# A decoder block on eight cores: two of the first weight loads are issued by ScalarE's queue instead of SyncE's

## The chip, the cores and the metric

The kernel runs on one Trainium2 chip, on 8 of its cores, as one program per core with no exchange between them. The metric is the device time in microseconds of the slowest of the eight cores. The three runs shown for the kernel before have a median of 337.37 us (337.19 to 337.39).

## What is computed

One hybrid decoder layer on 512 tokens of width 1024, in float32:

```
h = RMSNorm(x)
q, k, v, g_ret, u_val, u_gate, gate_a, gate_b = split(h @ w_in)
a = (silu(g_ret) * GroupNorm(retention(rotary(q), rotary(k), v))) @ w_ret_proj
b = silu(LayerNorm(causal_depthwise_conv31(u_val * sigmoid(u_gate)))) @ w_conv_proj + b_conv_proj
x = x + (sigmoid(gate_a) * a + sigmoid(gate_b) * b) @ w_out
x = x + PEER(RMSNorm(x))
out = RMSNorm(x)
```

PEER is a feed-forward part with 16384 experts: each token's query scores 2 x 128 keys in 8 heads, 16 experts per head are picked, and for each the row `u` of one table is dotted with the token, passed through gelu, multiplied by a gate and used as the weight of the row `v` of a second table.

## The kernel before, in words

**Split over the cores.** Each core owns 64 tokens (T) and computes everything of them. It also gets a window of 512 tokens (`xw`, its own 64 being the last) from which it makes the keys and values that its tokens look back on, and the conv's history. All weights are read by every core.

**Two stages of transfers.** In the first, 34 loads of weights of 1 MB each go through ten slots of SBUF, `wslot0` to `wslot9`, and a few more opened later. Each weight has a place in the list `LOADS` (load 0 is the query's two column blocks, loads 1 and 2 are the value half of the conv branch, "UV", loads 3 and 4 its gate half, "UG", load 5 the keys', "K", and so on) and a slot in `LOAD_SLOT`. In the second stage, 64 MB of rows of the expert table are gathered by indirect transfers that GpSimd issues at line 861, 1 MB each, into 8 slots of the tile `rows`. A slot is free again when TensorE has used its `v` half (line 652), so at most 8 gathers are under way. Each gather waits for indices that come out of the first stage.

**Queues.** Every engine runs its own list of instructions in order, and a transfer is started by the engine that issues it. SyncE issues nearly everything from memory (lines 359 to 381): the left half of the last x tile, `prm` (the parameters), the left half of load 0, the right half of load 0, loads 1 and 2, `thin_rope`, the three other x tiles, `cst`, load 3 and so on. A load into a slot that was used before waits first until TensorE has read the old weights (`load`, line 351 on). ScalarE issues one load at its start, the right half of the last x tile (line 714), and then waits for it. The profile calls SyncE's transfers q1, ScalarE's q10 and GpSimd's gathers q0.

**TensorE's order at the start**, written out by hand (the list `JOBS`, and the code after line 466): 4 filler matmuls on zeros (`warm`, line 466), the transposes of the last x tile (line 460), 9 more fillers, then the job Q (line 414, 32 matmuls in the trace, 16 for each half of load 0), a small broadcast job RB (line 479), then UV, whose first half needs load 1 and whose second half needs load 2 (line 414, 32 matmuls each), then the transposes of the three other x tiles, the rotary tables CS (line 486), UG (line 414, loads 3 and 4), K (line 496, load 5) and the rest of the first stage without a break of note. Q waits for the left half of load 0 on the semaphore `q_left_in`, and ahead of its second block on `w_in[0]`, which the right half of load 0 sets. UV waits for `w_in[1]` and then `w_in[2]`:

```
for part in range(parts):
    load = FIRST_LOAD[job] + part
    if job == "Q":
        pe.wait_ge(q_left_in, 16)
    else:
        weights_in(load)
```

VectorE scales the transposed x with `prm` (line 901), so it needs that load; later it works through the conv's 31 taps (line 959) and in the second stage through the dot products with the gathered rows (line 1194).

Of the kernel before, what the change touches and what calls it, by code (L numbers as in the profile page):

```python
# [23 lines left out]
D = 1024  # L24
# [110 lines left out]
def last_read(slot):  # L135

    return max((load for load, w in zip(LOADS, LOAD_SLOT) if w == slot), key=JOB_AT.get)
# [29 lines left out]
def build(nc, xw, weights, table, keys, consts, params, rowp, rope, out):  # L167
# [3 lines left out]
    def at(name, shape, kb, dt=F32):  # L171
        return nc.alloc_sbuf_tensor_at(name, shape, dt, offset=base + int(kb * KB))
# [24 lines left out]
    wslot = [at(f"wslot{w}", [P, 2 * DC * P], kb) for w, kb in enumerate(SLOT_KB)]  # L197
# [95 lines left out]
    def wide(ap):  # L293
        return ap.rearrange("p a b -> p (a b)")
# [5 lines left out]
    def sem(name):  # L300
        return ctx.enter_context(nc.semaphore(name))
# [6 lines left out]
    w_in = [sem(f"w_in{i}") for i in range(len(SLOT_KB))]  # L308
# [26 lines left out]
    def done(eng, job):  # L335

        eng.wait_ge(pe_done, JOB_AT[job] + 1)
# [11 lines left out]
    @block.sync  # L349
    def _(sp):  # L350
        def load(i):
            if LOAD_AFTER[i] is not None:
                done(sp, LOAD_AFTER[i])
            sp.dma_start(wslot[LOAD_SLOT[i]][:, :], weights[i]).then_inc(w_in[LOAD_SLOT[i]], 16)

        def load_x(tt):
            sp.dma_start(xr[:, tt, :], xw[tt * P:(tt + 1) * P, :]).then_inc(x_in[tt], 16)

        sp.dma_start(xr[:, WT - 1, 0:HD], xw[SEQ - P:SEQ, 0:HD]).then_inc(x_in[WT - 1], 16)
        sp.dma_start(prm[:, :], params).then_inc(prm_in, 16)  # L360
        sp.dma_start(wslot[0][:, 0:D], weights[0][:, 0:D]).then_inc(q_left_in, 16)
        sp.dma_start(wslot[0][:, D:], weights[0][:, D:]).then_inc(w_in[0], 16)
        load(1)
        load(2)
        sp.dma_start(thin_rope[:, :], rope).then_inc(rope_in, 16)
        for tt in range(WT - 1):
            load_x(tt)
        sp.dma_start(cst[:, P:], consts).then_inc(cst_in, 16)
        for i in range(3, 6):
            load(i)  # L370
        for i in range(6, FIRST_LOAD["RO"] + 2):
            load(i)
        sp.dma_start(thin_rows[:, :], rowp).then_inc(rowp_in, 16)
        for i in range(FIRST_LOAD["GB"], FIRST_LOAD["QT0"] + 2):
            load(i)
        done(sp, last_read(W_SLOTS - 1))
        sp.dma_start(wide(keyT[:, :, :]), keys).then_inc(key_in, 16)
        for i in range(FIRST_LOAD["QT1"], len(LOADS)):
            load(i)
        sp.wait_ge(fin_done, 1)  # L380
        sp.dma_start(out[:, 0:2 * P], x1[:, 0:2 * P]).then_inc(out_done, 16)
        sp.wait_ge(out_done, 16)
# [316 lines left out]
    def _(act):  # L699
# [10 lines left out]
        def squares(tt):  # L710
            act.wait_ge(x_in[tt], 16)
            act.activation(junk[:, :], xr[:, tt, :], ACT.Square, accum_out=ssq[:, tt:tt + 1]).then_inc(sq_done, 1)

        act.dma_start(xr[:, WT - 1, HD:], xw[SEQ - P:SEQ, HD:]).then_inc(x_right_in, 16)
        act.wait_ge(x_right_in, 16)
        squares(WT - 1)
        act.wait_ge(r2_done, 1)
# [625 lines left out]
```

## Time and profile before

| what | value |
|---|---|
| median of 3 runs | 337.37 us (337.19 to 337.39) |
| the profiled execution, device time | 337.38 us |
| its span, slowest core (core 2) | 335.6 us |
| spans of the eight cores | 331.5 to 335.6 us |
| TensorE busy | 267.5 us (80% of the span) |
| VectorE busy | 182.8 us (54%) |
| ScalarE, GpSimd busy | 56.3 and 75.1 us (17%, 22%) |
| moved by the transfers | 106.89 MB, mean 319 GB/s |
| chain that ended last, by engine | DMA 46%, PE 39%, DVE 8% |

The device time is 1.8 us more than the longest span: this much lies around the instructions. In the rows PE is TensorE, PEld its weight loads, DVE VectorE, ACT ScalarE, POOL GpSimd, SPq the issuing of SyncE and ACTq that of ScalarE. "PEclk" or "clock" is the granted TensorE clock as a share of full speed. The DMA share is the mean busy share of a core's 16 DMA engines.

### The profile page before, as it was taken

The numbers are of one execution on the slowest core, as the hardware profiler recorded it, in microseconds if no ns is written. First come the engines' busy times: TensorE is split into PE (matmuls) and PEld (weight loads), VectorE is DVE, ScalarE is ACT, GpSimd is POOL, SyncE is SP. The second block draws the span as 40 slices with busy tenths as digits, with TensorE's granted clock in tenths as the row PEclk, the third lists the DMA queues.
The fourth block names the chain that finished last, engine by engine and source line by source line (L and its number), as shares of the span: only waits on it lengthen the run. The fifth ranks groups of instructions, "written<-read, shape, count | busy, mean of one in ns | idle before, by whom it ended". The sixth has DMA issues, their size and how long they took to land.

```text
span 335.6 us, 4603 instructions; the slowest of 8 cores (331.5 to 335.6 us)
## 1 busy us (share of the span) xinstructions
PE 267.5 (80%) x1604; PEld 126.0 (38%) x1604; DVE 182.8 (54%) x694; ACT 56.3 (17%) x113; POOL 75.1 (22%) x98
## 2 busy tenths in 40 slices
PE   8999999999999984869586797567776685687763
PEld 6998443886356542213232132111311121121110
DVE  2232899953222582896547873697534434344453
ACT  3242122113500242220004000030000000000003
POOL 2000054000210071223322243323323322322400
PEclk9999999999999979676989797797987778958799
DMA  6999999999999999999999999999999999999951
GB/s 179 281 347 324 340 333 341 323 351 332 340 334 343 329 362 294 348 327 332 329 330 343 331 331 325 338 339 332 343 335 324 340 334 332 341 327 346 324 200 37
DMA packets 16066, 106.89 MB, mean 319 GB/s; under 512 B 1798, under 2 KB 2310, under 8 KB 3756
## 3 DMA queue, kind: packets, MB, share of 16 engines
q0 software_dynamic: 9504, 67.11, 59.5%
q1 hardware_dynamic: 6252, 39.10, 35.3%
q10 hardware_dynamic: 288, 0.39, 0.4%
q8 instruction: 13, 0.21, 0.3%
q14 instruction: 9, 0.07, 0.1%
HBM read 106.33 MB, written 0.26 MB: 318 GB/s over the span
## 4 chain that ended last, share of the span: by engine, by line
DMA 46%; PE 39%; DVE 8%; issue 2%; POOL 2%; ACT 1%; SPq 1%; DVEq 0%; ACTq 0%
DMA rows<-table,idx 41%; PE psum L426 10%; PE psum L652 6%; DVE rows L1194 5%; DMA wslot<-weights 4%; PE psum L522 4%; PE psum L496 4%; PE psum L414 3%; PE psum L441 3%; PE psum L643 3%; POOL rows L861 2%; PE psum L547 1%; PE psum L511 1%; DVE picked L1139 1%; PE psum L460 1%
## 5 line engine op out<-in xcount | busy, mean ns | idle before, releaser
L1194 DVE SCALAR_TENSOR_TENSOR rows<-rows,psum 128x1024 f32<-128x1024 f32 x64 | 78.1, 1221 | 71.8 <-DMA rows<-table,idx 67.5
L643 PE MATMUL psum<-hsplit,sel 64*128 64x512 f32 x256 | 50.7, 485 | 56.1 <-DVEq L889 56.1
L861 POOL DMA_INDIRECT rows<-table,idx x62 | 58.6, 945 | 153.1 <-PE psum L652 122.5
L652 PE MATMUL psum<-rows,wide_w 128*32 128x512 f32 x512 | 87.0, 811 | 1.1 <-DMA rows<-table,last_idx 0.7
L643 PEld LDWEIGHTS psum<-hsplit,sel 64*128 64x128 f32 x256 | 21.7, 206 | 100.5 <-DVEq L889 92.5
L803 ACT ACTIVATE ge<-dots 128x2 f32<-128x2 f32 (+1 forms) x34 | 6.9, 203 | 164.3 <-DVE rows L1194 164.2
L652 PEld LDWEIGHTS psum<-rows,wide_w 128*32 128x32 f32 x512 | 16.2, 133 | 46.4 <-issue 34.2
L959 DVE SCALAR_TENSOR_TENSOR cacc<-cpad,prm,cacc 128x64 f32<-128x64 f32 x120 | 30.2, 329 | 0.1
L414 PEld LDWEIGHTS psum<-xT,wslot 128*128 128x128 f32 x160 | 18.3, 192 | 1.1 <-issue 0.8
L414 PE MATMUL psum<-xT,wslot 128*128 128x96 f32 (+1 forms) x160 | 18.6, 275 | 0.1
L426 PE MATMUL psum<-wslot,hT 128*64 128x512 f32 (+1 forms) x96 | 18.0, 524 | 0.0
L426 PE MATMUL psum<-wslot,hnT 128*64 128x256 f32 x128 | 15.7, 397 | 0.1
L844 POOL TENSOR_TENSOR ktmp<-kraw,cs 128x512 f32<-128x512 f32 x4 | 5.2, 1318 | 43.2 <-ACT kraw L702 43.2
L1207 DVE TENSOR_TENSOR wide_w<-ge,gm 128x16 f32<-128x16 f32 (+1 forms) x34 | 6.4, 188 | 15.1 <-ACT ge L803 14.4
L522 PE MATMUL psum<-scm,xr 128*128 128x256 f32 x64 | 14.0, 379 | 0.0
L496 PE MATMUL psum<-xT,wslot 128*128 128x512 f32 x32 | 13.9, 594 | 0.0
L522 PEld LDWEIGHTS psum<-scm,xr 128*128 128x128 f32 x64 | 12.2, 190 | 1.7
L426 PEld LDWEIGHTS psum<-wslot,hnT 128*64 128x64 f32 x128 | 9.1, 143 | 8.2 <-issue 4.1
L854 POOL CAST sel<-pair 128x64 fp32r<-128x64 f32 x16 | 2.9, 237 | 36.6 <-issue 36.6
L1139 DVE SCALAR_TENSOR_TENSOR picked<-cst,pf,cande 128x54 bf16<-128x54 f32 (+1 forms) x56 | 10.7, 256 | 0.0
L426 PEld LDWEIGHTS psum<-wslot,hT 128*64 128x64 f32 x96 | 6.7, 137 | 9.2 <-issue 8.1
L466 PE MATMUL psum<-hs 128*128 128x256 f32 x26 | 7.9, 465 | 1.3 <-DVE hs L891 1.3
(186 smaller groups left out, 225.9 us busy)
## 6 DMA issues: line engine op xcount, KB each, us to landing
wslot<-weights SPq DMA_DIRECT2D x33, 1024.0 KB, 23.9
xr<-xw SPq DMA_DIRECT2D x3, 512.0 KB, 16.8
wslot<-weights SPq DMA_DIRECT2D x2, 512.0 KB, 7.0
keyT<-keys SPq DMA_DIRECT2D x1, 1024.0 KB, 15.9
rows<-table,idx POOLq DMA_INDIRECT x62, 18.4
xr<-xw SPq DMA_DIRECT2D x1, 256.0 KB, 4.1
xr<-xw ACTq DMA_DIRECT2D x1, 256.0 KB, 4.6
cst<-consts SPq DMA_DIRECT2D x1, 173.0 KB, 16.9
```

What stands on the lines that cost most here:

```text
L414: mm = pe.matmul(b[:, t * n:(t + 1) * n], w[:, c, :], rhs[:, c, :], start=(c == 0), stop=(c == DC - 1))
L426: mm = pe.matmul(b[half * T:(half + 1) * T, 0:n], lhs(c), w[:, q, half * n:(half + 1) * n], start=(c == 0), stop=(c == chunks - 1))
L441: mm = pe.matmul(b[half * T:(half + 1) * T, 0:2 * P], lhs(c), w[:, half * HD + piece * 2 * P:half * HD + (piece + 1) * 2 * P], start=(fres ...
L466: pe.matmul(psum[:, ACC, 0:H * T], hs[:, 0, 0:P], hs[:, 0, :], start=True, stop=True)
L496: mm = pe.matmul(b, w[:, c, :], xT[:, c, :], start=(c == 0), stop=(c == DC - 1))
L522: mm = pe.matmul(b[:, j * H * T:(j + 1) * H * T], xr[:, mt, c * P:(c + 1) * P], scm[:, mt, :], start=(mt == 0), stop=(mt == WT - 1))
L643: mm = pe.matmul(psum[:, BANK["BC", g][half], :], sel[tok, g % NT, :], hsplit[tok, part, :], start=(part == 0), stop=(part == 1))
L652: mm = pe.matmul(psum[q * 32:(q + 1) * 32, ACC, :], wide_w[:, g % Z_SLOTS, th, NT - 1 - n:NT - 1 - n + T // 2], rows[:, slot, 1, half * HD ...
L861: pool.indirect_dma_start(rows[:, g % G_SLOTS, :, :].rearrange("p a d -> p (a d)"), None, table, bass.IndirectOffsetOnAxis(idx[:, g // SNT ...
L959: ins = dve.scalar_tensor_tensor(cacc[:, ch, :], src, PR("dww", ch * TAPS + k), cacc[:, ch, :], ALU.mult, ALU.add)
L1139: n_k = step(dve.scalar_tensor_tensor(picked[:, k, 0:n], C("iota")[:, 0:n], pf[:, s, k:k + 1], cande[:, s, 0:n], ALU.is_equal, ALU.mult, a ...
L1194: dve.scalar_tensor_tensor(u, u, 1.0, psum[:, b:b + 2, :].rearrange("p b d -> p (b d)"), ALU.mult, ALU.mult, accum_out=dots[:, g:g + 1]).t ...
```

## The change

ScalarE issues two of the loads right behind its own first one, before it waits; SyncE no longer issues them. Load 2 keeps its slot and its semaphore. All that SyncE issues behind them moves up.

```diff
@@ SyncE
         sp.dma_start(xr[:, WT - 1, 0:HD], xw[SEQ - P:SEQ, 0:HD]).then_inc(x_in[WT - 1], 16)
         sp.dma_start(prm[:, :], params).then_inc(prm_in, 16)
         sp.dma_start(wslot[0][:, 0:D], weights[0][:, 0:D]).then_inc(q_left_in, 16)
-        sp.dma_start(wslot[0][:, D:], weights[0][:, D:]).then_inc(w_in[0], 16)
         load(1)
-        load(2)
         sp.dma_start(thin_rope[:, :], rope).then_inc(rope_in, 16)
         for tt in range(WT - 1):
             load_x(tt)
@@ ScalarE
         act.dma_start(xr[:, WT - 1, HD:], xw[SEQ - P:SEQ, HD:]).then_inc(x_right_in, 16)
+        act.dma_start(wslot[0][:, D:], weights[0][:, D:]).then_inc(w_in[0], 16)
+        act.dma_start(wslot[2][:, :], weights[2]).then_inc(w_in[2], 16)
         act.wait_ge(x_right_in, 16)
         squares(WT - 1)
```

## Rows read from the trace of the kernel before

**Rows 1.** Cores view: span and mean granted clock of some cores.
```profile
core 0: 335.5 us, clock 0.892
core 2: 335.6 us, clock 0.887
core 3: 333.2 us, clock 0.907
core 5: 334.0 us, clock 0.905
```

**Rows 2.** The page's strip of 40 slices: DMA busy tenths, and GB/s.
```profile
DMA  6999999999999999999999999999999999999951
GB/s 179 281 347 324 340 333 341 323 351 332 340 334 343 329 362 294 348 327 332 329 330 343 331 331 325 338 339 332 343 335 324 340 334 332 341 327 346 324 200 37
```

**Rows 3.** Chain that ended last, core 2, by time: start us, us, what.
```profile
3.22 15.08 DMA wslot<-weights
18.34 3.81 PE psum L414 x32
...
120.90 18.80 DMA rows<-table,idx
```

**Rows 4.** Timeline, core 2: start us, us, engine, line, count, idle before.
```profile
0.81 0.40 ACTq L714 DMA_DIRECT2D xr<-xw  x1
...
2.18 0.43 SPq L362 DMA_DIRECT2D wslot<-weights  x1
2.65 1.07 SPq L354 DMA_DIRECT2D wslot<-weights  x2
...
5.03 1.28 ACT L712 ACT_TABLE_LOAD   x1 [5.03 <-DMA xr<-xw]
...
6.82 4.07 PE L466 MATMUL psum<-hs 128*128 128x256 f32 x18
...
10.73 3.68 PE L414 MATMUL psum<-xT,wslot 128*128 128x64 f32 x32
...
14.52 7.63 PE L414 MATMUL psum<-xT,wslot 128*128 128x96 f32 x64
```

**Rows 5.** DMA view, core 2, issues at 2.2, 2.7 and 3.3 us: us to landing.
```profile
wslot<-weights SPq DMA_DIRECT2D x1, 512.0 KB, 7.8
...
wslot<-weights SPq DMA_DIRECT2D x1, 1024.0 KB, 10.8
...
wslot<-weights SPq DMA_DIRECT2D x1, 1024.0 KB, 15.1
```

**Rows 6.** DMA view, core 2, 2.4 to 4.6 us: queues, packets, MB, share.
```profile
q1 hardware_dynamic: 242, 0.38, 68.3%
q10 hardware_dynamic: 139, 0.26, 35.2%
```

**Rows 7.** Windows view: length, busy us of each engine, PEclk, DMA share, GB/s (core 3).
```profile
30.00:34.00 4.00, 4.00 (x29) 4.00 (x29) 0.00 (x0) 0.00 (x0) 0.00 (x0) 0.73 1.00 340
```

**Rows 8.** Timeline, UG's 64 matmuls on core 0 and on core 3.
```profile
26.38 7.38 PE L414 MATMUL psum<-xT,wslot 128*128 128x96 f32 x64
...
28.27 8.98 PE L414 MATMUL psum<-xT,wslot 128*128 128x96 f32 x64 [1.07 <-DMA wslot<-weights]
```

**Rows 9.** Timeline: K's first matmuls and first gather's issue, core 2, then core 3.
```profile
33.87 6.63 PE L496 MATMUL psum<-xT,wslot 128*128 128x512 f32 x15
116.98 1.13 POOL L861 DMA_INDIRECT rows<-table,idx  x1 [23.63 <-DVE idx L1159]
...
37.10 3.20 PE L496 MATMUL psum<-xT,wslot 128*128 128x512 f32 x7
120.19 1.13 POOL L861 DMA_INDIRECT rows<-table,idx  x1 [23.64 <-DVE idx L1159]
```

**Rows 10.** DMA view, core 2: 120 to 121 us, then q1 from 120.7 to 131 us.
```profile
q0 software_dynamic: 2, 0.02, 6.9%
...
q1 hardware_dynamic: 88, 0.58, 14.6%
```

**Rows 11.** DMA view, core 2: the weight load issued at 106 us, us to landing.
```profile
wslot<-weights SPq DMA_DIRECT2D x1, 1024.0 KB, 24.5
```

**Rows 12.** Windows view, core 3, at the turn from weights to gathers (columns as in rows 7).
```profile
120.00:122.00 2.00, 1.12 (x4) 0.20 (x2) 1.80 (x14) 0.98 (x2) 1.54 (x2) 1.00 0.68 270
122.00:124.00 2.00, 1.97 (x14) 0.99 (x16) 1.86 (x17) 1.11 (x2) 1.47 (x2) 1.00 0.94 217
```

**Rows 13.** Windows view, core 2: 3 to 4 us, and 5 to 10 us (columns as in rows 7).
```profile
3.00:4.00 1.00, 1.00 (x4) 0.73 (x4) 0.00 (x0) 0.00 (x0) 0.00 (x0) 1.00 0.98 337
5.00:10.00 5.00, 4.95 (x24) 4.58 (x24) 1.99 (x5) 4.88 (x7) 0.00 (x0) 1.00 0.99 251
```

## The prediction, made before the changed kernel was run

> **What bounds the kernel now.** I read four views in this order. The cores view says who counts: cores 0 and 2 end last, at 335.5 and 335.6 us [rows 1]. The strip says what is full: after the first two slices the DMA engines are busy in nine tenths or more of every slice, at some 330 GB/s, until the last two [rows 2]. So the end is set by bytes, unless something starves the transfers. The chain of waits starts with 15 us of weight load, turns to TensorE at 18.34 us, stays there for nearly all of the first stage, and enters the gathers at 120.9 us [rows 3]. The timeline of the first microseconds shows how tight TensorE's start is: the fillers end at 10.9 us, Q runs from 10.7, UV from 14.5 [rows 4], and the chain has UV's second half start when its weights land [rows 3].
>
> Where each load lands, on core 2 [rows 4, 5]: right half of load 0 at 2.2 + 7.8 = 10.0 us; load 1 at 2.65 + 10.8 = 13.5; load 2 at 3.2 + 15.1 = 18.3. TensorE needs load 1 at 14.5 and load 2 when half of UV is done, at 14.5 + 3.8 = 18.3. In the order before, each weight lands just ahead of, or at, its use.
>
> **The change part by part.**
>
> *Issuing.* SyncE loses two issues, 0.43 us and about 0.54 us (half of 1.07) [rows 4]. What it issues behind them joins a line that is already some 15 us long [rows 5], so starting 1 us earlier buys nothing by itself: 0. ScalarE gains the same two, from 1.2 to about 2.1 us. Its next act, the wait for the x tile, ends at 5.03 us [rows 4]: 0 as well, with 2.9 us of cover. No semaphore, slot or wait is added.
>
> *Order of arrival.* This is what the change really alters. While both queues had work, q1 and q10 moved 0.38 and 0.26 MB side by side [rows 6]; neither stands behind the other. Now the left half of load 0 and load 1 are on q1 behind `prm` (256 + 78 + 512 + 1024 = 1870 KB with the x half), and the right half and load 2 are on q10 (256 + 512 + 1024 = 1792 KB). The two lines are equally long, so they end together, when the same 3.66 MB as before are in: at 18.3 us, the time at which load 2 landed [rows 5]. Load 1 was there at 13.5 and now comes with or after load 2. The bounds for its landing are 13.5 (q1 served first) and 18.3; I take 18.3, as rows 6 show sharing. The left half of load 0 and `prm` come later too, by up to 5 us if q10's larger packets alternate one to one with q1's, but then Q (3.7 us of work) still ends before load 1 is in.
>
> By the Trainium skill, page "DMA: Bandwidth & Descriptors", section on queues, rings and completion order, each DMA engine goes round robin between the queues that have work; rows 6 agree as far as they reach. By that rule alone load 1 would land as I take it, at 18.3 us.
>
> *TensorE's delay.* UV starts at 18.3 instead of 14.5. Its second half no longer waits, so what moves is one half of UV: 3.8 us the 32 matmuls behind 18.34 us [rows 3]. Bounds 0 and 3.8; taken 3.7, as 18.34 + 3.81 = 22.15 becomes about 25.9.
>
> *The clock.* TensorE now stands still for some 3.5 us, in one gap or two. Core 3 shows what even 1.07 us of standing does: the same 64 matmuls of UG take 8.98 us instead of 7.38 [rows 8], and the granted clock of the stretch behind is 0.73, a mix of the levels 1.2 and 2.4 GHz [rows 7]. That is 1.6 us. Bounds 0 and about 3.2 (both Q and UV slow); taken 1.6. In sum TensorE is 5.3 us late at the end of UV on cores 0 and 2. On core 3 it is less: there UG waited for its own weights and ran slow, and 1.07 + 1.6 us of that go. Its delay is at most 5.3 - 2.7 = 2.6 us.
>
> *Down to the gathers.* From K on nothing takes up slack: K starts at 33.87 on core 2 and the first gather is issued at 116.98, 83.11 later; on core 3 these are 37.10 and 120.19, 83.09 later [rows 9]. So the first gather moves by all of the delay: to 122.3 on core 2, to 122.8 at most on core 3.
>
> *What the gathers lose.* Gathered rows begin to flow 3.7 us after the issue, at 120.7; 0.58 MB of weights are still to come then, 1.7 us at 333 GB/s [rows 10]. If the gathers come 5.3 us later, the average DMA engine runs dry for 5.3 - 1.7 = 3.6 us. That is the upper bound. The lower bound is 0: the load issued at 106.0 lands only at 130.5 [rows 11], so at least one engine, on which everything waits, still has weights long after the others. Two facts place the value between them. Core 3 already issues its first gather 3.2 us later than core 2, shows a hole at 120 to 124 us (270 and 217 GB/s for 333, about 1.1 us worth) [rows 12], and still ends 2.4 us earlier [rows 1, 9]. So up to 120.2 us a later first gather costs the end nothing that can be seen. The rest, from 120.2 to 122.3, is 2.1 us; the lagging engine's own weights cover part. I take 1.4 us. From the first gather on there is nothing that gives it back: the transfers are full to the end [rows 2].
>
> *Sum.* 0 (issuing) + 1.4 (dry time out of a delay of 3.7 + 1.6). Core 2's span goes from 335.6 to 337.0, core 3's from 333.2 to at most 335.8 (all of its delay), so core 2 or 0 still ends last. With the 1.8 us around the span: 338.8 us. The profiled execution (337.38) is at the median of the runs (337.37), so nothing is corrected.
>
> **The rivals.**
>
> *A. The delay is covered: no change, 337.4 us (337.0 to 338.0).* Either load 1 comes soon enough, or the lagging engine hides all of the later gathers. For it: core 3 and core 5 (334.0) end before cores 0 and 2 though late [rows 1]; row 11's 130.5 us. Against: between 120.7 and 130.5 that engine shares its time with gathers. If they take half of it, its weights alone are done in about 5 us, near 125.6, and the gathers would flow from 126.0, so its cover is used up. It decides for this side if the first gather comes before about 120.5 us. This includes that the change doesn't act: if q1 were served first, load 1 lands at 13.5 and all stays. Rows 6 speak against that.
>
> The same page's section that issuing engines are not separate DMA queues says that spreading issues saves only the sequencer's time. Taken by itself this rule gives this rival: 1 us of issuing behind a full line, and 337.4 us.
>
> *B. Faster, 336.1 us.* The start is badly used: from 5 to 10 us, with q1 alone at work, the engines are busy but move 251 GB/s; with both queues at 3 to 4 us they move 337 [rows 13]. If two queues keep the higher rate over those 5 us, the same 1.26 MB take 3.7 us. All weights, load 1 too, are in 1.3 us earlier, TensorE's delay shrinks with them, and as the lagging engine was never idle the end comes 1.3 us earlier. For it: the rates. Against: the slow microseconds are those of the weights that all cores read, and they may be slow on any queue; and it needs rival A's cover in full. It decides only if the weight stage is ahead by more than the gathers lose.
>
> *C. Slower by the whole dry time, 341.0 us.* 335.6 + 3.6 + 1.8: no engine covers anything, because with the others dry the lagging engine catches up. Against: core 3's free 3.2 us.
>
> **How the numbers follow.** About 0.2% (0.67 us) is what a measurement of this kernel can tell from no change. My forecast (338.1 to 340) has 0.40, C (340 to 341.5) 0.14, A 0.28, B 0.18. So slower 0.54, the same 0.28, faster 0.18. The time is the forecast's, 338.8. The range must leave out no more than 0.2: it goes down to 336.4, leaving out half of B, and up to 341.0, leaving out half of C. The forecast's own range is 338.1 to 340.
>
> **What would show it.** Right: load 1 landing at 17 to 19 us and load 2 at 18.3 or before; UV's 64 matmuls starting near 18.3 with a wait on weights of 2.5 to 3.7 us ahead of them or split with Q; a granted clock under 1.00 between 14 and 24 us and UV longer than 7.6 us; K starting near 39 us and the first gather near 122 on core 2, cores closer together than now; a hole in GB/s at 122 to 126 us. Wrong: K at 34 us (no delay: rival A by order); gather at 122 without a later end (A by cover); over 300 GB/s between 5 and 10 us and weights landing a microsecond earlier throughout (B). If the last TensorE-bound step (K to first gather) is not 83.1 us any more, my transport of the delay is wrong.

## The result, and the profile after

The changed kernel is slower: 342.92 us against 337.35 us (medians of 10 runs each, taken side by side), ratio 1.0161 with a 95% interval of 1.0135 to 1.0187, or 5.6 us. The forecast had the sign and not the size: 338.8 us, with 341.0 as its upper end. The profiled execution took 341.92 us.

The cores view of it. Every core is now at 336 us or above; the slowest is core 4, and core 2, which the prediction followed, went from 335.6 [rows 1] to 339.2.

```profile
core 2: 339.2 us, clock 0.881
core 3: 336.2 us, clock 0.884
core 4: 340.1 us, clock 0.855
```

The page's strip, for the slowest core, against [rows 2]: two thin places that weren't there, 287 and 236 GB/s and then 308, 227 and 308.

```profile
GB/s 200 264 347 331 325 333 324 338 328 348 335 287 236 321 308 227 308 345 328 336 336 336 335 323 341 335 326 325 335 340 339 338 329 333 343 334 337 312 334 68
```

The timeline of core 2, against [rows 4] (line 412 is line 414 of before):

```profile
1.24 0.46 ACTq L713 DMA_DIRECT2D wslot<-weights  x1
1.73 0.45 ACTq L714 DMA_DIRECT2D wslot<-weights  x1
...
6.24 4.05 PE L464 MATMUL psum<-hs 128*128 128x256 f32 x18
...
13.94 7.06 PE L412 MATMUL psum<-xT,wslot 128*128 128x64 f32 x32 [3.66 <-DMA wslot<-weights]
...
20.80 0.74 PE L477 MATMUL psum<-rdiag,ones 128*128 128x128 f32 x2
...
21.33 9.70 PE L412 MATMUL psum<-xT,wslot 128*128 128x96 f32 x64
...
35.49 7.38 PE L412 MATMUL psum<-xT,wslot 128*128 128x96 f32 x64
...
42.71 2.77 PE L494 MATMUL psum<-xT,wslot 128*128 128x512 f32 x6
```

Q waits 3.66 us for weights, starts 3.2 us later than before and takes 7.06 us where it took 3.68. UV starts at 21.3 us, 6.8 us late, and takes 9.70 us. K starts at 42.71 us, 8.84 us late.

The DMA view of core 2, issues at 1.24 and 1.73 us (ScalarE) and at 1.71 and 2.18 us (SyncE), us to landing, against [rows 5]:

```profile
wslot<-weights ACTq DMA_DIRECT2D x1, 512.0 KB, 6.2
...
wslot<-weights ACTq DMA_DIRECT2D x1, 1024.0 KB, 13.4
...
wslot<-weights SPq DMA_DIRECT2D x1, 512.0 KB, 12.1
wslot<-weights SPq DMA_DIRECT2D x1, 1024.0 KB, 15.9
```

So the right half lands at 7.4 us, the left half at 13.8, load 2 at 15.1 and load 1 at 18.1. The left half, needed first, comes 6.4 us after the right one. The windows view of core 2 (length, busy us of each engine, clock, DMA share, GB/s) shows the clock and, further on, where the transfers run dry:

```profile
14.00:26.00 12.00, 12.00 (x57) 12.00 (x57) 1.88 (x4) 3.45 (x6) 0.00 (x0) 0.50 1.01 323
...
100.00:104.00 4.00, 4.00 (x27) 1.73 (x24) 1.12 (x2) 0.00 (x0) 2.19 (x13) 1.00 0.51 186
...
120.00:124.00 4.00, 3.72 (x37) 2.55 (x38) 3.21 (x21) 1.82 (x3) 0.00 (x0) 1.00 1.00 324
124.00:128.00 4.00, 3.09 (x23) 1.57 (x20) 2.61 (x20) 1.36 (x3) 1.89 (x2) 1.00 0.34 143
128.00:132.00 4.00, 4.00 (x20) 1.67 (x18) 3.86 (x30) 2.49 (x4) 3.09 (x4) 0.60 0.69 238
```

The granted clock is 0.50, the level of 1.2 GHz, over all of 14 to 26 us. The gap at 124 to 132 us holds 8 x 333 - 4 x (143 + 238) = 1140 KB less than at the usual rate, 3.4 us worth. It lies between the last weights and the first gathered rows, which wait for the first gather's issue:

```profile
125.81 1.14 POOL L861 DMA_INDIRECT rows<-table,idx  x1 [23.63 <-DVE idx L1159]
```

It is issued 8.83 us later than in [rows 9], and still 83.10 us behind K's start.

### The profile page after: what moved, and what is told of

Its sections match the earlier page's. It is cut to its first block, busy times and chain, and to the rows that moved or that the text cites. A ratio compares the mean times of both kernels' runs of the same rounds, so it can differ in the third digit from the quotient of the medians.

```text
span 340.1 us, 4603 instructions; the slowest of 8 cores (336.2 to 340.1 us)
## 1 busy us (share of the span) xinstructions
PE 274.2 (81%) x1604; PEld 135.7 (40%) x1604; DVE 183.2 (54%) x694; ACT 56.4 (17%) x113; POOL 75.5 (22%) x98
## 4 chain that ended last, share of the span: by engine, by line
PE 46%; DMA 35%; DVE 11%; issue 3%; ACT 2%; POOL 1%; POOLq 0%; SPq 0%; DVEq 0%; ACTq 0%
DMA rows<-table,idx 27%; PE psum L424 11%; PE psum L412 7%; PE psum L650 6%; DVE rows L1194 6%; DMA rows<-table,last_idx 5%; PE psum L520 4%; PE psum L494 4%; DMA wslot<-weights 4%; PE psum L641 3%; PE psum L439 3%; DVE picked L1139 2%; PE psum L545 1%; PE psum L509 1%; PE psum L458 1%
## 5 line engine op out<-in xcount | busy, mean ns | idle before, releaser
L641 PE MATMUL psum<-hsplit,sel 64*128 64x512 f32 x256 | 55.0, 528 | 48.1 <-DVEq L889 46.5
L650 PE MATMUL psum<-rows,wide_w 128*32 128x512 f32 x512 | 81.9, 767 | 1.9 <-DMA rows<-table,last_idx 1.6
L641 PEld LDWEIGHTS psum<-hsplit,sel 64*128 64x128 f32 x256 | 24.7, 229 | 89.7 <-DVEq L889 73.5
L412 PE MATMUL psum<-xT,wslot 128*128 128x96 f32 (+1 forms) x160 | 24.0, 325 | 3.9 <-DMA wslot<-weights 3.9
L412 PEld LDWEIGHTS psum<-xT,wslot 128*128 128x128 f32 x160 | 23.8, 241 | 5.0 <-issue 5.0
L1207 DVE TENSOR_TENSOR wide_w<-ge,gm 128x16 f32<-128x16 f32 (+1 forms) x34 | 6.4, 187 | 15.5 <-ACT ge L803 15.1
L494 PE MATMUL psum<-xT,wslot 128*128 128x512 f32 x32 | 13.9, 593 | 0.0
L494 PEld LDWEIGHTS psum<-xT,wslot 128*128 128x128 f32 x32 | 6.0, 190 | 7.2 <-issue 7.2
## 6 DMA issues: line engine op xcount, KB each, us to landing
wslot<-weights SPq DMA_DIRECT2D x1, 512.0 KB, 12.3
```

The lines of the kernel that those rows point to most:

```text
L412: mm = pe.matmul(b[:, t * n:(t + 1) * n], w[:, c, :], rhs[:, c, :], start=(c == 0), stop=(c == DC - 1))
L494: mm = pe.matmul(b, w[:, c, :], xT[:, c, :], start=(c == 0), stop=(c == DC - 1))
L641: mm = pe.matmul(psum[:, BANK["BC", g][half], :], sel[tok, g % NT, :], hsplit[tok, part, :], start=(part == 0), stop=(part == 1))
L650: mm = pe.matmul(psum[q * 32:(q + 1) * 32, ACC, :], wide_w[:, g % Z_SLOTS, th, NT - 1 - n:NT - 1 - n + T // 2], rows[:, slot, 1, half * HD ...
```

## The experiments

All ratios are to the kernel before, run on the same chip in the same job, with 95% intervals. Landings and starts are those of core 2 unless said otherwise.

**1. Only the right half moves.**

```diff
@@ against the changed kernel
         load(1)
+        load(2)
-        act.dma_start(wslot[2][:, :], weights[2]).then_inc(w_in[2], 16)
```

> Only the right half of load 0 goes to ScalarE's queue; load 2 stays on SyncE's behind load 1. Theory of order (each DMA engine takes packets of q1 and q10 in turn, so a load is as late as its own queue's packets plus an equal number of the other's): q10 holds 8 packets per engine, which pass beside prm's, so the left half lands near 10 us (7.9 before, 13.8 in the changed kernel), load 1 at 13.5, load 2 at 18.3. Q starts at 10.7 to 11, K on core 2 near 34, first gather near 117, time within 0.3% of before. Rival (any load on a second queue costs by itself): slower by a good part of the 1.6%.

Measured: 0.9983 (0.9964 to 1.0001). The left half lands at 1.7 + 9.3 = 11.0 us; Q starts on its heels and runs at full clock. The DMA view of the left half's issue, and the timeline (line 413: Q, then UV):

```profile
wslot<-weights SPq DMA_DIRECT2D x1, 512.0 KB, 9.3
```

```profile
11.11 3.76 PE L413 MATMUL psum<-xT,wslot 128*128 128x64 f32 x32
14.98 7.38 PE L413 MATMUL psum<-xT,wslot 128*128 128x96 f32 x64
```

So one more load on the second queue costs nothing that can be seen here. K starts at 34.3 us.

**2. Only load 2 moves.**

```diff
@@ against the changed kernel
+        sp.dma_start(wslot[0][:, D:], weights[0][:, D:]).then_inc(w_in[0], 16)
-        act.dma_start(wslot[0][:, D:], weights[0][:, D:]).then_inc(w_in[0], 16)
```

> Only load 2 goes to ScalarE's queue; the right half stays on SyncE's. Theory of order: load 2's 8 KB packets pass beside prm's, so load 2 lands first of all weights (near 10 us), prm near 8 to 10, the left half near 12, the right half near 13.5, load 1 near 18. Q starts near 12, TensorE idles about 3 us before load 1; granted clock 0.50 for a while. K is 4 to 8 us later than before; time 0.7 to 1.5% over before. Rival (only both moves together are harmful): within 0.3% of before.

Measured: 1.0092 (1.0065 to 1.0119). Load 2 now lands at 1.2 + 10.3 = 11.5 us, the left half at 1.7 + 11.8 = 13.5 and load 1 at 18.1. The DMA view of the first two, and the timeline of Q and UV:

```profile
wslot<-weights ACTq DMA_DIRECT2D x1, 1024.0 KB, 10.3
...
wslot<-weights SPq DMA_DIRECT2D x1, 512.0 KB, 11.8
```

```profile
13.69 7.06 PE L413 MATMUL psum<-xT,wslot 128*128 128x64 f32 x32 [3.04 <-DMA wslot<-weights]
21.08 8.55 PE L413 MATMUL psum<-xT,wslot 128*128 128x96 f32 x64
```

Load 2 is the harmful half of the change. The loss is less than in the changed kernel. On four cores the left half came by 12.0 us, and K started there at 38.5 to 40.4 us, against 41.3 to 42.4 on the other four.

**3. The changed kernel with TensorE kept busy.**

```diff
-WARM = (4, 9)
+WARM = (4, 17)
```

> The changed kernel with 17 fillers in place of 9 after the first transposes, so that TensorE is busy until the left half lands. Theory of the clock: Q then takes 3.7 us and not 7.1, UV 7.4 and not 9.7, and UV starts at 18.1 where load 1 lands. K near 37.5 on core 2 (42.7 in the changed kernel, 33.9 before), first gather near 120.5, time 0 to 0.5% over before. Rival (what costs is the order of the transfers, the clock is incidental): as slow as the changed kernel, 1.6% over before.

Measured: 1.0017 (1.0001 to 1.0034). The order in which the transfers are issued is that of the changed kernel; nine tenths of the loss is gone. The timeline of core 0 (line 464 the fillers, 412 Q, 477 RB):

```profile
7.11 7.53 PE L464 MATMUL psum<-hs 128*128 128x256 f32 x34
14.73 3.76 PE L412 MATMUL psum<-xT,wslot 128*128 128x64 f32 x32
18.32 0.44 PE L477 MATMUL psum<-rdiag,ones 128*128 128x128 f32 x2
```

Q still starts late, behind the fillers or at the left half's landing, but the granted clock is 1.00 on every core from 10 to 30 us. On core 0 Q takes 3.76 us and UV 7.28, and K starts at 37.5 us in the mean of the cores (42.1 in the changed kernel). On core 2 the fillers took 9.0 us and held Q up until 16.5, so that K started there at 39.3 us and not near 37.5.

**4. The kernel before with an artificial delay.** 8, 14, 20 or 22 fillers between RB and UV; all transfers as before, full clock throughout.

```diff
@@ against the kernel before
+        warm(20)
         columns("UV", 2, xT[:, :, SEQ - CW:], CW)
```

> The kernel before with 8 fillers (3.6 us) between RB and UV. If the end depends only on how late TensorE is, as with 17 fillers in the changed kernel: K near 37.5, first gather near 120.6, 0 to 0.4% over before. If every microsecond of TensorE's delay beyond the 1.7 us of left-over weights counts in full: 0.6%.

> The kernel before with 14 fillers (6.3 us) between RB and UV: the middle of the curve. 3.7 us of delay cost 0.17%, some 9 us cost 1.25 to 1.6%. If there is a free stretch and then every microsecond counts, K near 40 and first gather near 123 give 0.6 to 0.9%; if the loss grows in proportion from zero: 0.9 to 1.1%.

> The kernel before, with 20 fillers (9.1 us) between RB and UV; all transfers on the queues of before. If the end depends only on how late TensorE is: K near 43 and first gather near 126 as in the changed kernel, the same two holes in GB/s (100 to 108 us, 124 to 132 us), and 1.4 to 1.8% over before. If half of the loss came from the transfers being interleaved on two queues: 0.7% or less.

> The kernel before with 22 fillers (10 us) between RB and UV, so that K starts near 42.2 on all cores, the changed kernel's mean. If the delay of TensorE is the whole cause, the ratio is that of the changed kernel within the intervals, 1.4 to 1.7%; if the two queues cost something beside it, it stays at 1.2 to 1.3%.

> The changed kernel itself, on the same chip as the one with 22 fillers. 1.6% over before; equal to the fillers' kernel if the delay is the whole cause, 0.3 to 0.4% above it if not.

The last is the changed kernel itself beside the 22 fillers. With the other runs put in, ordered by the first gather's issue (mean of the eight cores, from the first row of line 861 on each):

| kernel | first gather, us | ratio to before |
|---|---|---|
| right half only (1) | 117.6 | 0.9983 (0.9964 to 1.0001) |
| before | 118.2 | 1 |
| 8 fillers | 119.7 | 1.0011 (0.9996 to 1.0025) |
| load 2 late (6) | 119.9 | 1.0021 (1.0000 to 1.0042) |
| changed, 17 fillers (3) | 120.6 | 1.0017 (1.0001 to 1.0034) |
| 14 fillers | 122.3 | 1.0069 (1.0051 to 1.0087) |
| three loads on q10 (7) | 122.7 | 1.0070 (1.0043 to 1.0097) |
| load 2 only (2) | 123.8 | 1.0092 (1.0065 to 1.0119) |
| 20 fillers | 124.8 | 1.0125 (1.0101 to 1.0150) |
| loads exchanged (5) | 125.2 | 1.0165 (1.0143 to 1.0187) |
| changed | 125.2 | 1.0161 (1.0135 to 1.0187) |
| 22 fillers | 125.4 | 1.0167 (1.0142 to 1.0193) |
| changed, again | 125.5 | 1.0163 (1.0133 to 1.0193) |

Up to some 120 us the end hardly moves. From 120.6 to 125.4 us, 4.8 us of delay, it moves by 1.50% or 5.1 us: one for one, as closely as intervals of 0.2 to 0.3% (up to 1 us) can tell. The 22 fillers cost what the changed kernel costs, with every load on the queue of before. So the delay of TensorE is the whole cause within these intervals, and what the interleaving costs beside it, if anything, is under some 0.4%. With 22 fillers, core 2's transfers run dry in the same place, from 124 us on:

```profile
120.00:124.00 4.00, 4.00 (x37) 2.59 (x35) 3.10 (x21) 1.14 (x2) 0.00 (x0) 1.00 0.98 330
124.00:128.00 4.00, 3.09 (x15) 1.51 (x16) 3.30 (x27) 1.89 (x5) 2.60 (x3) 0.92 0.43 111
```

The 20 fillers came out somewhat below their forecast of 1.4 to 1.8%, and their first gather 1.2 us before the 126 us expected.

**5. The changed kernel with loads 1 and 2 exchanged.**

```diff
@@ against the changed kernel
-        load(1)
+        load(2)
-        act.dma_start(wslot[2][:, :], weights[2]).then_inc(w_in[2], 16)
+        act.dma_start(wslot[1][:, :], weights[1]).then_inc(w_in[1], 16)
```

> The changed kernel with loads 1 and 2 exchanged: load 1 on ScalarE's queue, load 2 on SyncE's, so that load 1 lands near 15 and load 2 near 18. If the late left half (13.8 us) with the half clock behind it sets TensorE's delay, load 1's own lateness was hidden: Q still 7.1 us long, UV from 21 us, K near 42.5, time 1.3 to 1.8% over before. If load 1's landing at 18 us is the cause, as the prediction had it: K near 39 or earlier and 0.8% or less.

Measured: 1.0165 (1.0143 to 1.0187), no better than the changed kernel. Load 1 lands at 1.7 + 12.3 = 14.0 us instead of 18.1, and it doesn't help, as Q ends at 20.9. The DMA view of load 1 and the left half, and Q's row in the timeline:

```profile
wslot<-weights ACTq DMA_DIRECT2D x1, 1024.0 KB, 12.3
wslot<-weights SPq DMA_DIRECT2D x1, 512.0 KB, 11.9
```

```profile
13.79 7.06 PE L412 MATMUL psum<-xT,wslot 128*128 128x64 f32 x32 [3.05 <-DMA wslot<-weights]
```

This is the experiment against my own step: load 1's lateness, on which the prediction rested, is hidden behind a slow Q.

**6. Load 2 on ScalarE's queue, but issued behind the square root** (at 7.7 us on core 2, 10.9 on core 5, instead of 1.7).

```diff
@@ against the changed kernel
-        act.dma_start(wslot[2][:, :], weights[2]).then_inc(w_in[2], 16)
         act.wait_ge(x_right_in, 16)
...
         act.activation(rst3, r2[:, WT - 1:WT], ACT.Sqrt).then_inc(rt3_done, 1)
+        act.dma_start(wslot[2][:, :], weights[2]).then_inc(w_in[2], 16)
```

> Both loads on ScalarE's queue, but load 2 only behind its square root at 9 us, so that it can't pass the left half. Theory of order: left half near 11 us, Q from 11 at full clock (3.7 us), load 1's and load 2's packets alternate and both land at 17 to 18. UV starts near 17.5 after an idle of 2 to 3 us; K near 37 with full clock or 39 with a stretch at 0.5; 0.1 to 0.7% over before, well under the changed kernel. This is the course that the prediction described. Rival (load 2 on q10 costs wherever it stands): 1.3% or more.

Measured: 1.0021 (1.0000 to 1.0042). Both loads are on the second queue and nearly all of the loss is gone, so what counts is whom load 2 passes. The cores differ in the clock. Core 2 waits 1.62 and 0.72 us and stays at full clock; core 5 waits 1.00 and then, for load 2 (10.9 + 11.1 = 22.0 us), 2.45 us, and the half of UV behind that takes 5.44 us instead of 3.71. The timelines of core 2 (Q, UV) and core 5 (UV's halves):

```profile
11.26 3.76 PE L412 MATMUL psum<-xT,wslot 128*128 128x64 f32 x32 [1.62 <-DMA wslot<-weights]
16.01 7.38 PE L412 MATMUL psum<-xT,wslot 128*128 128x96 f32 x64 [0.72 <-DMA wslot<-weights]
```

```profile
15.82 3.71 PE L412 MATMUL psum<-xT,wslot 128*128 128x96 f32 x32
21.98 5.44 PE L412 MATMUL psum<-xT,wslot 128*128 128x96 f32 x32 [2.45 <-DMA wslot<-weights]
```

Load 1 came at 14 to 16 us, earlier than I had expected.

**7. The left half on ScalarE's queue too, ahead of the right half.**

```diff
@@ against the changed kernel
-        sp.dma_start(wslot[0][:, 0:D], weights[0][:, 0:D]).then_inc(q_left_in, 16)
+        act.dma_start(wslot[0][:, 0:D], weights[0][:, 0:D]).then_inc(q_left_in, 16)
         act.dma_start(wslot[0][:, D:], weights[0][:, D:]).then_inc(w_in[0], 16)
```

> The changed kernel with the left half on ScalarE's queue too, ahead of the right half: three loads on the second queue, in the order of use. Theory of order: the left half passes beside prm (lands by 9), the right half and load 2 pass beside load 1 (12 to 14) and the rope and x tiles. No load is late, Q at 10.5 to 11 and full clock, K near 34, 0.2% faster to 0.2% slower than before. Rival (work on the second queue costs by itself, more of it more): 1.6% or more over before.

Measured: 1.0070 (1.0043 to 1.0097). My expectation was wrong: the left half is early, but now the right half runs beside load 1 and lands at 14.4 us on core 3. Q is cut in two, as core 3's timeline shows (line 411: Q's halves, then UV):

```profile
10.69 1.89 PE L411 MATMUL psum<-xT,wslot 128*128 128x64 f32 x16
14.46 3.68 PE L411 MATMUL psum<-xT,wslot 128*128 128x64 f32 x16 [1.87 <-DMA wslot<-weights]
...
18.46 9.99 PE L411 MATMUL psum<-xT,wslot 128*128 128x96 f32 x64
```

I had put the right half at 12 to 14 us and not held that against its use at 12.6. A wait of 1.87 us and a half clock follow, for the same reason as in the changed kernel.

No version beats the kernel before by more than the interval: the right half alone, 0.9983, reaches 1.0001.

## Why the prediction was wrong

**Issuing: right.** ScalarE's two issues ended at 2.2 us, its wait for the x tile at 4.2 us.

**Order of arrival: half right.** Load 1 landed at 18.1 us, as taken (18.3), and load 2 before it. But the two lines, equal in bytes, did not end together: q10's was in at 15.1 us. The other half was in the same paragraph as a remark: left half and `prm` later "by up to 5 us". `prm` came 0.7 us earlier (5.3 for 6.0). The left half came 5.9 us later, 13.8 for 1.7 + 6.2 = 7.9, and that is the arrival that mattered. The DMA view of core 2 before, the issue at 1.71 us:

```profile
wslot<-weights SPq DMA_DIRECT2D x1, 512.0 KB, 6.2
```

In the changed kernel the left half, with packets of 4 KB, ran beside load 2, with packets of 8 KB, one for one. The DMA view of core 2 from 8 to 12 us (queue, packets, MB, share of 16 engines):

```profile
q10 hardware_dynamic: 75, 0.61, 55.8%
q1 hardware_dynamic: 75, 0.30, 38.5%
```

Each queue moved 75 packets, and so q10 twice the bytes of q1. The Trainium skill says in "DMA: Bandwidth & Descriptors", section on queues, rings and completion order, that each DMA engine takes the queues in turn, packet by packet. The two equal counts agree with that.

**The step that failed: "Q (3.7 us of work) still ends before load 1 is in".** I priced Q at full clock, although I had set down that TensorE stands still for "some 3.5 us, in one gap or two". My clock paragraph even had "both Q and UV slow" as its upper bound, but I did not carry that back to Q's end. The wait ahead of Q was 3.66 us, the clock went to 0.50, and Q took 7.06 us. It ended at 21.0 us instead of 17.6 (13.9 + 3.7), past load 1's landing, and so load 1's time no longer entered (experiment 5).

**The clock term: mis-sized.** I took 1.6 us from [rows 8]. Measured on core 2: Q + 3.4, RB + 0.3, UV + 2.1, in sum 5.8. The clock stayed at half not for one stretch as on core 3, but from 13 to 26 us. Experiment 3 shows it to be the larger part: fillers in the wait bring K from 42.1 to 37.5 us in the mean. K's whole delay on core 2, 8.8 us, is 3.2 (Q's late start) and these 5.8, less 0.2 by which the rows overlap. Forecast were 5.3, and the upper bounds, 3.8 and 3.2, add up to 7.0 only. Core 3 waited 3.64 us as well, and its K came 3.2 us later (40.26 for 37.10), where I had at most 2.6. In the mean of the cores K is 7.0 us late.

**Down to the gathers: right.** K to first gather is 83.1 us in the changed kernel and in every experiment.

**What the gathers lose: the free part right, the rest wrong.** "So up to 120.2 us a later first gather costs the end nothing that can be seen" fits the table (119.7 us: 1.0011; 119.9 us: 1.0021). Beyond it I let the lagging engine cover a third (1.4 of 2.1 us counted); the fillers show that it covers nothing. The 14 fillers put the first gather at 122.3 us, where the forecast had it on core 2, and cost 0.69% or 2.3 us: even with its own delay the forecast was 0.9 us short. With the right delay, my own rule without that discount gives 125.8 - 120.2 = 5.6 us, and 5.6 were measured. That it agrees to a tenth is luck: 125.8 is core 2 of one execution, in which that core's span rose by 3.6 us only, and 5.6 is a difference of medians of the slowest core. The upper bound of 3.6 us was the dry time for a delay of 5.3 us, and so fell with that delay.

**A hole that I hadn't foreseen.** SyncE's later loads wait for slots that TensorE frees, so they too are issued 8.8 us later, and the line of transfers behind them shrinks. `keyT` landed 15.9 us after its issue before, and 7.2 us after it in the changed kernel, by the DMA views of core 2, before and after:

```profile
keyT<-keys SPq DMA_DIRECT2D x1, 1024.0 KB, 15.9
...
keyT<-keys SPq DMA_DIRECT2D x1, 1024.0 KB, 7.2
```

At 100 to 104 us core 2 is down to 186 GB/s, 0.6 MB short. The kernel with 22 fillers has the same hole on other cores, so it comes with TensorE's delay and not with the second queue. The windows view of its core 0:

```profile
100.00:104.00 4.00, 4.00 (x26) 1.79 (x22) 1.04 (x2) 0.00 (x0) 2.36 (x14) 1.00 0.52 166
```

The bytes say that this hole counts too. In the mean of the eight cores (windows view) the transfers move 334 GB/s from 96 to 120 us before, 301 in the changed kernel and 294 with 22 fillers; from 120 to 160 us they move 328, 304 and 300. By an estimate from these means, at 333 GB/s, the changed kernel is 2.4 us short in the first stretch and 2.9 in the second, together 5.3 for the 5.6 us lost. With 17 fillers (experiment 3) the first stretch is as full as before, 333 GB/s, and the loss is 0.17%. The prediction priced the second hole alone. No run has the early hole without the late one, so this split is a count of bytes and not an experiment.

**The rivals.** A (covered) fell with the delay, though its mechanism is real up to 120 us. B (a faster start): from 5 to 10 us core 2 moved 241 GB/s, no more than the 251 of [rows 13], by the windows view:

```profile
5.00:10.00 5.00, 5.00 (x27) 4.47 (x25) 1.99 (x5) 4.37 (x7) 0.00 (x0) 1.00 0.95 241
```

C named the right regime, that no engine covers the dry time, with the wrong delay. The Trainium skill says in "DMA: Bandwidth & Descriptors", section on issuing engines not being separate DMA queues, that starting transfers from several engines saves only the sequencer's time to start them. The trace agrees as far as the rate goes (241 for 251 GB/s). The time was not the same, 342.92 us and not rival A's 337.4, as the order of arrival changed with the queue.

## What to carry to other kernels

Moving a transfer to a second queue changes who waits for whom. Here the two queues advanced packet by packet (75 and 75 from 8 to 12 us), so a load with small packets, needed at once, was overtaken by one with large packets that nobody needed yet. Before such a move, write down each load's landing and its use, and give each wait of TensorE two prices: the wait alone, and the wait with the work behind it at half clock (Q: 7.06 us for 3.68). Where a later stage is full of transfers, find the issue that opens it and ask up to which time its delay is free; beyond that it counted one for one here.

## What the runs showed that I had not expected

The granted clock fell to 0.50 near 13 us, within the wait of 3.66 us, and stayed there to 26 us, although TensorE shows 12.00 us of busy time in the 12 us from 14 to 26. On core 3 of the kernel before, a wait of 1.07 us had cost 1.6 us. After the 3.04 us of experiment 2, Q ran for 7.06 us as well. Waits of 1.62 and 0.72 us in experiment 6 cost no clock at all, and one of 2.45 us cost 1.7 us. Nor does the length of the wait decide alone: in the same run core 3 waited 2.38 us ahead of UV's second half and stayed at full clock, while core 0 waited 1.70 us and took 7.07 us for it. The timelines of core 3 and core 0:

```profile
21.84 3.81 PE L412 MATMUL psum<-xT,wslot 128*128 128x96 f32 x32 [2.38 <-DMA wslot<-weights]
...
20.48 7.07 PE L412 MATMUL psum<-xT,wslot 128*128 128x96 f32 x32 [1.70 <-DMA wslot<-weights]
```

What decides between these wasn't tried.
